# A hybrid decoder block in one launch: the second-half projection blocks move behind the mixer's step on TensorE, and their copy by one place

## Chip, cores and metric

One core of a Trainium2 chip runs the whole layer in one launch. The time is device microseconds of one execution. Three runs of the kernel before gave a median of 1879.44 us (1877.47 to 1879.7). The engines are TensorE (PE in the profile, its weight load PEld), VectorE (DVE), ScalarE (ACT), GpSimd (POOL) and SyncE (SP); a q behind a name means the engine's instruction queue.

## What is computed

512 tokens of width 1024, all in float32. The reference, cut down:

```
h = rms_norm(x, norm_mix_g)
p = h @ w_in                                  # q, k/v of three attention branches, gates, RWKV inputs
y_nsa  = nsa_mixer(q, kc, vc, ks, vs, kw, vw, gates, ...)   # 8 heads x 64, causal
y_rwkv = rwkv7_mixer(p_rwkv, mu, ...)         # p + (prev - p) * mu, then a recurrence over tokens
x = x + concat([y_nsa, y_rwkv]) @ w_out
h = rms_norm(x, norm_ffn_g)
# PEER: 8 heads, 16 experts per head and token out of 16384
experts, gates = top-16 of the sums of two top-16 lists of key scores
act = gelu(einsum('cd,ckd->ck', h, u[experts]))
x = x + einsum('ck,ckd->cd', act * gates, v[experts])
out = rms_norm(x, norm_final_g)
```

## The kernel before

Tokens are worked in four tiles of 128 (`t` = 0 to 3). An opening projects the first 256 tokens, runs the mixer for tile 0 and the first routings. Then comes one long loop that all engines walk in step: `n` = 0 to 33, of which 0 to 31 are (token tile, PEER head) pairs, and 16 ticks in each. A pair (n, tick) is called a place here, numbered 16n + tick. At every place VectorE does one dot product of a gathered row of `u` with `h` (`dot`, L1832) and a piece of the routing; GpSimd issues the gathers of `u` (L501) and of `v` (L512) in one fixed order, each into a ring of 8 slots: a gather of `u` waits until the dot product of 8 gathers ago has read its slot, and a gather of `v` until TensorE's weighted sum (`add_rows`, L1010, ticks 6, 10, 14 and 2) has read its slot.

Between these pieces the mixer of the next tile runs ahead. It is written as a generator on each engine (`before(t)`: `attention`, `recurrence`, `mixed`), 86 stages for a tile. `Ahead.until(n, tick)` advances it as far as `due` says: 86 stages over 94 places for tile 1, over 124 places for tiles 2 and 3. So most places have one stage of it and a few have none.

A second generator, `later_half`, projects the second 256 tokens (`project_later`), which tiles 2 and 3 need. It has 20 blocks, j = 0 to 19. Block j is due at place 4 + 6j (n 0 tick 4 to n 7 tick 6), with these parts:

- TensorE: 8 matmuls 128x256 (L597) into PSUM bank 6, or bank 7 while `mixed` holds bank 6.
- ScalarE: waits for them and copies the bank out (L1094, L1096, or L1098 and L1099). Three places later it issues the stores of the block and the load of the weights of block j + 2 (L1080, L1107, L1111, L1116).
- VectorE, for blocks 6 to 19 alone: mixes neighbouring tokens (L1535, L1537), which waits for the copy.

Bank 6 is also one of the three banks that `attention` and `recurrence` rotate through. `free(b)` makes TensorE wait until the last reader of bank b is done, and `held` notes who that is.

Other lines that the prediction names: L623 writes a head's attention scores, L1561 reads them on VectorE, both at one row per stage and through one bank. L632 and L635 transpose the probabilities into bank 6 and L1161 copies them out on ScalarE. L983 (`index_rows`, tick 0) needs L1817, the end of VectorE's routing. L989 (`weight_rows`, tick 2) needs L1860. In the recurrence L682 makes two small projections, L1193 is ScalarE's reader of both (two rounds of four instructions), L697 needs L1606, and L675 needs L1596.

Of the kernel before, what the change touches and what calls it, by code (L numbers as in the profile page):

```python
# [109 lines left out]
def flow(nc, K):  # L110
# [197 lines left out]
    def due_later(n, tick):  # L308

        return min(max((16 * n + tick - 4) // 3 + 1, 0), 2 * len(LATER))  # L310

    def later_bank(run):

        return B7 if run % K.STAGES > K.STAGES - 11 else B6
# [24 lines left out]
    with nc.Block() as block_:  # L339
# [183 lines left out]
        def _(pe):  # L523
# [66 lines left out]

            def project_later(ahead):
                for j, chunk in enumerate(LATER):
                    b = later_bank(ahead.run)
                    pe.wait_ge(w2_ring_in[j % 2], 16 * (j // 2) + 16)
                    free(b)
                    for c in range(DC):
                        mm = pe.matmul(ps[:, b, 0:HALF], ring2[:, j % 2, c, :], hT_b[:, c, :],  # L597
                                       start=(c == 0), stop=(c == DC - 1))
                    mm.then_inc(out2, 1)
                    held[b] = kept2, j + 1  # L600
                    yield
                    yield
# [421 lines left out]
            index_rows(0)  # L1024
            ahead = Ahead((stage for t in range(1, NT) for stage in before(t)), due)
            later_half = Ahead(project_later(ahead), due_later)
            for n in range(N + 2):
                for tick in range(16):
                    if tick == (0 if n else 2) and n + 1 < N:
                        index_rows(n + 1)  # L1030
                    if tick == 2:
                        if 2 <= n:
                            add_rows(n - 2, 3)
                        if 1 <= n <= N:
                            weight_rows(n - 1)
                    if tick in (3, 4) and n + 2 < N:
                        queries(n + 2, tick - 3)
                    if tick == 5 and n + 2 < N:
                        scores(n + 2)
                    if tick in (6, 10, 14) and 1 <= n <= N:  # L1040
                        add_rows(n - 1, (tick - 6) // 4)
                    later_half.until(n, tick)
                    ahead.until(n, tick)

        @block_.scalar
        def _(act):
# [33 lines left out]
                act.dma_start(ring2[:, j % 2, :, :].rearrange("p c n -> p (c n)"),  # L1080
                              K.w_ch[column[LATER[j]]]).then_inc(w2_ring_in[j % 2], 16)

            def project_later(ahead):
                for j, chunk in enumerate(LATER):
                    b = later_bank(ahead.run)
                    act.wait_ge(out2, j + 1)
                    if 1 <= j <= 2:
                        act.wait_ge(dup2_in, 64 * j)
                    elif 3 <= j <= 6:
                        act.wait_ge(q2_stored, 16 * (j - 2))  # L1090
                    elif j > 6:
                        act.wait_ge(mixed2, rw_later[chunk])
                    if chunk in (CKS, CKW):
                        ins = copy(st2[:, 0:HALF], ps[:, b, 0:HALF])  # L1094
                    elif chunk < CR:
                        ins = nc.scalar.mul(st2[:, 0:HALF], ps[:, b, 0:HALF], HD ** -0.5)  # L1096
                    else:
                        copy(st2[:, 0:1], edge[:, chunk - CR:chunk - CR + 1])  # L1098
                        ins = copy(st2[:, 1:HALF + 1], ps[:, b, 0:HALF])  # L1099
                    ins.then_inc(kept2, 1)  # L1100
                    yield
                    if chunk < CR:
                        act.wait_ge(kept2, j + 1)
                    if chunk in (CKS, CKW):
                        for g in range(2):
                            for half in range(2):
                                act.dma_start(K.kdup[half * HD:(half + 1) * HD, chunk - CKS, g, HALF:T],  # L1107
                                              st2[g * HD:(g + 1) * HD, 0:HALF]).then_inc(dup2_in, 16)
                    elif chunk < CR:
                        c = chunk - CQ  # L1110
                        act.dma_start(K.q_dram[2:4, :, c * P:(c + 1) * P].rearrange("t p n -> p t n"),  # L1111
                                      st2[:, 0:HALF].rearrange("p (t n) -> p t n", n=P)).then_inc(q2_stored, 16)
                    else:
                        c = chunk - CR
                        act.wait_ge(mixed2, rw_later[chunk] + 1)
                        act.dma_start(K.m_dram[2:4, :, c * P:(c + 1) * P].rearrange("t p n -> p t n"),  # L1116
                                      mx2.rearrange("p (t n) -> p t n", n=P)).then_inc(m2_stored, 16)
                    if j + 2 < len(LATER):
                        load_later(j + 2)
                    yield  # L1120
# [295 lines left out]
            keep_scores(1)  # L1416
            exps(0)
            ahead = Ahead((stage for t in range(1, NT) for stage in before(t)), due)
            later_half = Ahead(project_later(ahead), due_later)
            for n in range(N + 2):  # L1420
                if n and n < N and n % NH == 0:
                    bring_near(n // NH)
                for tick in range(16):
                    if tick == 2 and n == 0:
                        exps(1)
                    if tick == 1 and 1 <= n <= N:
                        tanh(n - 1)
                    if tick == 3 and n > NH and n % NH == 1:
                        finish(n // NH - 1, 0)
                    if tick in (3, 4) and 1 <= n <= N:  # L1430
                        if tick == 3:
                            keep_weights(n - 1)
                        blocks(n - 1, tick - 3)
                    if tick == 5 and n + 2 < N:
                        keep_queries(n + 2)
                    if tick == 6 and n + 2 < N:
                        keep_scores(n + 2)
                    if tick == 7 and n > NH and n % NH == 1:
                        finish(n // NH - 1, 1)
                    if tick == 14 and n + 2 < N:  # L1440
                        exps(n + 2)
                    later_half.until(n, tick)
                    ahead.until(n, tick)

        @block_.vector
        def _(dve):
# [78 lines left out]
                        ts(g, g, 0.5, 0.5, mul, add).then_inc(tok_kept, 1)  # L1525
                    yield

            def project_later(ahead):
                for j, chunk in enumerate(LATER):
                    if chunk >= CR:  # L1530
                        w, c = rw_later[chunk], chunk - CR
# [364 lines left out]
                route(0, part)  # L1896
            keep_rows(0)
            ahead = Ahead((stage for t in range(1, NT) for stage in before(t)), due)
            later_half = Ahead(project_later(ahead), due_later)
            for n in range(N + 2):  # L1900
                for tick in range(16):
                    if n < N:
# [11 lines left out]
                        best_keys(n + 2, tick - 6)  # L1914
                    if tick >= 11 and n + 2 < N:
                        route(n + 2, tick - 11)
                    later_half.until(n, tick)
                    ahead.until(n, tick)


def block_kernel(nc, x, vecs, w_ch, w_tok, pe_k, pe_v, w1_k, w1_v, w2_k, w2_v, lora_w, lora_a,
                 lora_g, w_out, g_ffn, wq_sk, peer_u, peer_v, g_fin, out):
    with ExitStack() as ctx:
# [42 lines left out]
        K.STAGES = STAGES  # L1966

        flow(nc, K)


# [62 lines left out]
```

## Time and profile before

| | |
|---|---|
| median of 3 runs | 1879.44 us |
| profiled execution, its own time | 1877.9 us |
| its span in the trace | 1876.2 us |
| PE / DVE / ACT / POOL busy | 68% / 61% / 26% / 53% |
| gathers of `u` and `v` | 73.3% of the 16 DMA engines' span |
| loop starts | about 276 us |

The span is the stretch from the first to the last instruction; 1.7 us of the execution's own time lie outside it. In the rows below a bracket at a row's end is idle time of the engine just before the row, and what ended it. DMA share is the mean busy share of the 16 DMA engines; values a little above 1 occur where all of them are occupied.

### The profile page before, as it was taken

How to read it: one execution, taken by the hardware profiler on the slowest of the kernel's cores; microseconds unless marked ns; L12 is line 12 of the kernel's file. 1: busy time of each engine (PE TensorE's matmuls, PEld its weight loads, DVE VectorE, ACT ScalarE, POOL GpSimd, SP SyncE). 2: the span in 40 equal slices, each digit the busy share in tenths (PEclk: the TensorE clock that was granted, in tenths of full speed). 3: DMA queues.
4: the chain of work that ended last, by engine and by line, in shares of the span. 5: the costliest groups of instructions: out<-in, count | busy, mean ns of one | idle time of the engine just before them, and what ended most of it. 6: DMA issues, size and time to landing. Idle time of an engine off the chain costs nothing.

```text
span 1876.2 us, 22134 instructions
## 1 busy us (share of the span) xinstructions
PE 1283.9 (68%) x7318; PEld 797.9 (43%) x7318; DVE 1143.9 (61%) x3184; ACT 486.1 (26%) x1554; POOL 988.2 (53%) x1075
## 2 busy tenths in 40 slices
PE   6999867986888788658875787578754435444333
PEld 5888645554675444326632344366421112222000
DVE  3434237566755677677766776878676666666650
ACT  1144312343112234333122354321221112111001
POOL 3000013465444565666656666666576666666773
PEclk9999876797979878778888798788787766566667
DMA  5430338898879999999999999999999999999996
GB/s 207 135 115 1 132 108 291 297 398 323 324 265 378 393 366 354 410 384 384 379 414 409 409 408 409 371 380 381 413 409 409 409 409 390 409 409 409 409 408 235
DMA packets 176000, 635.33 MB, mean 339 GB/s; under 512 B 20240, under 2 KB 26384, under 8 KB 174480
## 3 DMA queue, kind: packets, MB, share of 16 engines
q0 software_dynamic: 147456, 536.94, 73.3%
q1 hardware_dynamic: 18560, 79.73, 11.3%
q10 hardware_dynamic: 9872, 17.26, 2.5%
q8 instruction: 60, 0.98, 0.2%
q14 instruction: 52, 0.43, 0.1%
HBM read 626.11 MB, written 5.64 MB: 337 GB/s over the span
## 4 chain that ended last, share of the span: by engine, by line
DMA 21%; PE 16%; DVE 10%; POOL 8%; issue 5%; ACT 2%; POOLq 0%; ACTq 0%; DVEq 0%
DMA sb<-in_peer_v,sb 14%; DMA sb<-in_peer_u,sb 6%; PE ps L1010 6%; DVE sb L1832 5%; POOL sb L512 4%; POOL sb L501 4%; PE ps L965 3%; PE ps L715 2%; PE ps L623 1%; ACT sb L1376 1%; PE ps L973 1%; PE ps L707 0%; PE ps L842 0%; PE ps L841 0%; DVE sb L1591 0%
## 5 line engine op out<-in xcount | busy, mean ns | idle before, releaser
L501 POOL DMA_INDIRECT sb<-in_peer_u,sb x512 | 486.6, 950 | 463.8 <-DVE sb L1817 252.2
L1832 DVE CUSTOM_DVE_ANT_0 sb<-sb,ps 128x1024 f32<-128x1024 f32 x512 | 619.9, 1214 | 165.2 <-DMA sb<-in_peer_u,sb 163.8
L512 POOL DMA_INDIRECT sb<-in_peer_v,sb x512 | 486.0, 949 | 404.4 <-PE ps L1010 261.4
L1010 PE MATMUL ps<-sb 128*32 128x512 f32 x2048 | 356.0, 828 | 355.4 <-DMA sb<-in_peer_v,sb 355.3
L1010 PEld LDWEIGHTS ps<-sb 128*32 128x32 f32 x2048 | 72.4, 136 | 541.7 <-issue 538.1
L965 PE MATMUL ps<-sb 128*128 128x128 f32 x1024 | 157.4, 322 | 25.6 <-ACT sb L1368 19.4
L965 PEld LDWEIGHTS ps<-sb 128*128 128x128 f32 x1024 | 150.2, 235 | 35.1 <-issue 34.6
L715 PE MATMUL ps<-sb 128*128 128x128 f32 (+1 forms) x960 | 125.1, 287 | 0.6 <-DVE sb L1591 0.6
L715 PEld LDWEIGHTS ps<-sb 128*128 128x128 f32 x960 | 118.2, 201 | 12.8 <-issue 9.9
L1376 ACT ACTIVATE sb<-sb 128x32 f32<-128x32 f32 x512 | 112.8, 307 | 1.0
L1561 DVE CUSTOM_DVE_ANT_0 sb<-ps,sb 128x32 f32<-128x32 f32 (+4 forms) x96 | 37.0, 386 | 93.5 <-PE ps L623 56.2
L623 PE MATMUL ps<-sb 64*128 64x32 f32 (+4 forms) x192 | 74.1, 470 | 25.6 <-DVE sb L1561 25.3
L554 PE MATMUL ps<-sb 128*128 128x256 f32 x384 | 89.0, 392 | 2.6 <-DVE sb L1465 1.7
L1182 ACT COPY sb<-ps 128x512 f32<-128x512 f32 x76 | 44.4, 586 | 166.4 <-PE ps L675 55.6
L597 PE MATMUL ps<-sb 128*128 128x256 f32 x320 | 84.8, 425 | 1.1 <-DVE sb L1591 0.9
L554 PEld LDWEIGHTS ps<-sb 128*128 128x128 f32 x384 | 74.5, 196 | 15.5 <-issue 2.7
L597 PEld LDWEIGHTS ps<-sb 128*128 128x128 f32 x320 | 67.4, 216 | 20.6 <-issue 10.3
L928 PE MATMUL ps<-sb 128*128 128x512 f32 x128 | 66.2, 660 | 5.6 <-DMA sb<-in_w_out 4.7
L1591 DVE TENSOR_TENSOR sb<-ps,sb 128x512 f32<-128x512 f32 x56 | 36.7, 686 | 51.1 <-PE ps L715 27.4
L1161 ACT COPY sb<-ps 32x128 f32<-32x128 f32 (+4 forms) x96 | 35.0, 364 | 114.2 <-PE ps L635 89.3
L1749 DVE MAX8 sb<-sb 128x8 f32<-128x128 f32 x64 | 15.5, 283 | 71.9 <-ACT sb L1351 71.9
L1356 ACT ACTIVATE sb<-sb 128x16 f32<-128x16 f32 x32 | 9.9, 309 | 175.7 <-DVE sb L1796 175.7
(254 smaller groups left out, 1665.9 us busy)
## 6 DMA issues: line engine op xcount, KB each, us to landing
sb<-in_wq_sk SPq DMA_DIRECT2D x64, 576.0 KB, 7.7
sb<-in_w_out SPq DMA_DIRECT2D x8, 2048.0 KB, 10.9
sb<-in_w_ch SPq DMA_DIRECT2D x22, 512.0 KB, 4.4
sb<-in_w_ch ACTq DMA_DIRECT2D x20, 512.0 KB, 8.8
sb<-in_peer_u,sb POOLq DMA_INDIRECT x512, 8.9
sb<-in_peer_v,sb POOLq DMA_INDIRECT x512, 8.7
sb<-in_x SPq DMA_DIRECT2D x8, 512.0 KB, 7.3
sb<-mixed_rows SPq DMA_DIRECT2D x3, 896.0 KB, 9.3
```

Of the source, the lines that this page charges most:

```text
L501: pool.indirect_dma_start(u_ring[:, s, :], None, K.peer_u, bass.IndirectOffsetOnAxis(ap=idx[:, n % 4, j:j + 1], axis=0)).then_inc(u_in[s], 16)
L512: pool.indirect_dma_start(v_ring[:, s, :], None, K.peer_v, bass.IndirectOffsetOnAxis(ap=idxT[:, n % 4, g:g + 1], axis=0)).then_inc(v_in[s] ...
L554: mm = pe.matmul(ps[:, b, at:at + HALF], ring[:, i % 3, c, :], hT[:, c, :], start=(c == 0), stop=(c == DC - 1))
L597: mm = pe.matmul(ps[:, b, 0:HALF], ring2[:, j % 2, c, :], hT_b[:, c, :], start=(c == 0), stop=(c == DC - 1))
L623: pe.matmul(ps[:, BS, 0:width(t, br)], B.q[half, pair, :], keys_, start=True, stop=True).then_inc(score_out, 1)
L715: mm = pe.matmul(ps[:, BANK[f"{name}{g}"], c * n:(c + 1) * n], lhs[:, c, :], r_[:, c, :], start=True, stop=True)
L928: mm = pe.matmul(ps[:, B5 + half, :], yT[:, c, :], w_out[:, c, half * 512:(half + 1) * 512], start=(c == 0), stop=(c == DC - 1))
L965: mm = pe.matmul(ps[:, 4, s * P:(s + 1) * P], wq[:, s, c, :], h2T[:, c, :], start=(c == 0), stop=(c == DC - 1))
L1010: mm = pe.matmul(ps[32 * j:32 * j + 32, half, :], block[:, n % 2, 4 * j + q, :], v_ring[:, p % RING, half * 512:(half + 1) * 512], start=F ...
L1182: Ar.done(copy(dst, bank(BANK[name])), name)
L1376: b = f(block[:, n % 2, g, :], place[:, g % 4, :], ACT.Copy, scale=wT[:, g:g + 1])
L1832: ttr(out=u_ring[:, s, :], in0=u_ring[:, s, :], in1=flat(ps[:, 2:4, :]), scale=1.0, scalar=0.0, op0=mul, op1=add, accum_out=z[:, n % 2, j: ...
```

## The change

On TensorE the two calls at the end of a place swap: the mixer's stage comes first, then the block that is due at this place. On ScalarE the copy of the block (and the stores and the load) comes one place later, at the head of that place, before its other work. On VectorE the mix comes one place later too, and behind that place's mixer stage. The bank is now chosen by TensorE's generator and noted, so that ScalarE reads the same. Nothing is added or taken away.

```
+    later_banks = {}
...
             def project_later(ahead):                     # tensor
                 for j, chunk in enumerate(LATER):
-                    b = later_bank(ahead.run)
+                    b = later_banks[j] = later_bank(ahead.run)
...
+                    ahead.until(n, tick)                   # tensor, end of a place
                     later_half.until(n, tick)
-                    ahead.until(n, tick)
...
-            def project_later(ahead):                      # scalar
+            def project_later():
                 for j, chunk in enumerate(LATER):
-                    b = later_bank(ahead.run)
+                    b = later_banks[j]
...
                 for tick in range(16):                     # scalar
+                    later_half.until(n, tick - 1)
                     if tick == 2 and n == 0:
                         exps(1)
...
-                    later_half.until(n, tick)
                     ahead.until(n, tick)
...
-                    later_half.until(n, tick)              # vector
                     ahead.until(n, tick)
+                    later_half.until(n, tick - 1)
```

The lines of the kernel after are two higher than those of before from here on (L597 is L599, L1535 is L1537). Where no mixer stage falls on a block's place, the block keeps its position on TensorE: blocks 9, 11, 13, 15, 18 and 19. The other fourteen move.

TensorE around block 1 (place 10), in the attention of tile 1; a bracket names the semaphores that a row waits for. Before:

```order
L623 MATMUL ps<-sb 128x256 [waits score_kept] x2
L597 MATMUL ps<-sb 128x256 [waits later_kept,later_w_in1]
L597 MATMUL ps<-sb 128x256 x7
L623 MATMUL ps<-sb 128x32 [waits score_kept]
L632 MATMUL ps<-sb 32x128 [waits later_kept,prob_scaled]
L623 MATMUL ps<-sb 128x256 [waits score_kept]
L635 MATMUL ps<-sb 128x128 [waits probT_kept,prob_scaled]
```

TensorE at the same place, now:

```order
L625 MATMUL ps<-sb 128x256 [waits score_kept] x2
L625 MATMUL ps<-sb 128x32 [waits score_kept]
L634 MATMUL ps<-sb 32x128 [waits later_kept,prob_scaled]
L599 MATMUL ps<-sb 128x256 [waits probT_kept,later_w_in1]
L599 MATMUL ps<-sb 128x256 x7
L625 MATMUL ps<-sb 128x256 [waits score_kept]
L637 MATMUL ps<-sb 128x128 [waits later_kept,prob_scaled]
```

The score and the transpose of this place stand ahead of the block. The block waits for the reader of the transpose (`probT_kept`), and the next transpose for the block's copy (`later_kept`).

TensorE around block 7 (place 46, n 2 tick 14), in the recurrence of tile 1. Before:

```order
L1010 MATMUL ps<-sb 32x512 x7
L597 MATMUL ps<-sb 128x256 [waits recur_act_step,later_w_in1]
L597 MATMUL ps<-sb 128x256 x7
L675 MATMUL ps<-sb 128x128 [waits recur_dve_step]
L675 MATMUL ps<-sb 128x128 x3
L983 MATMUL ps<-sb 128x16 [waits idxT_kept,key_score_kept,route_step]
L675 MATMUL ps<-sb 128x128 [waits later_kept,recur_dve_step]
```

TensorE at the same place, now:

```order
L1012 MATMUL ps<-sb 32x512 x7
L677 MATMUL ps<-sb 128x128 [waits recur_dve_step]
L677 MATMUL ps<-sb 128x128 x3
L599 MATMUL ps<-sb 128x256 [waits recur_act_step,later_w_in1]
L599 MATMUL ps<-sb 128x256 x7
L985 MATMUL ps<-sb 128x16 [waits idxT_kept,key_score_kept,route_step]
L677 MATMUL ps<-sb 128x128 [waits later_kept,recur_dve_step]
```

The transpose L675 stands ahead of the block, and L983 directly behind it.

VectorE for the same block 7. Before:

```order
L1806 TENSOR_TENSOR sb<-sb 128x512 [waits route_step]
L1535 TENSOR_TENSOR sb<-sb 128x256 [waits later_m_stored,later_kept]
L1537 SCALAR_TENSOR_TENSOR sb<-sb 128x256 [waits later_shifted]
L1633 TENSOR_TENSOR sb<-sb 128x512 [waits recur_dve_step]
L1635 SCALAR_TENSOR_TENSOR sb<-sb 128x512 [waits recur_act_step]
L1832 ISA sb<-sb,ps 128x1024 [waits u_in7]
L1832 ISA sb 128x1
L1810 TENSOR_REDUCE sb<-sb 128x16 [waits route_step]
L1814 CAST sb<-sb 128x16 [waits u_used,route_step]
L1817 TENSOR_TENSOR sb<-sb 128x128 [waits idxT_out]
```

VectorE for block 7, now:

```order
L1808 TENSOR_TENSOR sb<-sb 128x512 [waits route_step]
L1635 TENSOR_TENSOR sb<-sb 128x512 [waits recur_dve_step]
L1637 SCALAR_TENSOR_TENSOR sb<-sb 128x512 [waits recur_act_step]
L1834 ISA sb<-sb,ps 128x1024 [waits u_in7]
L1834 ISA sb 128x1
L1812 TENSOR_REDUCE sb<-sb 128x16 [waits route_step]
L1816 CAST sb<-sb 128x16 [waits u_used,route_step]
L1819 TENSOR_TENSOR sb<-sb 128x128 [waits idxT_out]
L1537 TENSOR_TENSOR sb<-sb 128x256 [waits later_m_stored,later_kept]
L1539 SCALAR_TENSOR_TENSOR sb<-sb 128x256 [waits later_shifted]
```

The mix of block 7 stood ahead of a stage, a dot product (L1832) and the end of the routing (L1817); now it stands behind all three.

## Rows read from the trace of the kernel before

**Rows 1.** The page: busy share of the DMA engines in tenths, 40 slices of 46.9 us.

```profile
DMA  5430338898879999999999999999999999999996
```

**Rows 2.** Stretches n = 0 to 7: length, busy time by engine, clock, DMA share, GB/s.

```profile
276.00:330.00 54.00, 35.26 (x122) 24.78 (x122) 40.02 (x148) 15.79 (x56) 22.48 (x25) 0.63 0.82 296
330.00:386.00 56.00, 50.36 (x236) 31.48 (x236) 32.71 (x116) 21.99 (x85) 25.20 (x28) 0.83 0.84 307
386.00:446.00 60.00, 38.99 (x218) 23.75 (x217) 37.25 (x96) 23.42 (x71) 34.85 (x37) 0.81 0.97 377
446.00:505.00 59.00, 48.93 (x350) 37.90 (x350) 40.65 (x103) 14.95 (x42) 29.11 (x31) 0.87 0.88 323
505.00:579.00 74.00, 65.36 (x434) 49.04 (x434) 41.58 (x102) 11.95 (x40) 30.07 (x33) 0.84 0.78 283
579.00:637.00 58.00, 43.66 (x198) 24.67 (x198) 34.80 (x92) 14.36 (x40) 32.04 (x35) 0.88 1.02 405
637.00:684.00 47.00, 37.70 (x164) 20.09 (x164) 34.00 (x112) 15.68 (x57) 29.15 (x31) 0.74 1.01 394
684.00:736.00 52.00, 45.84 (x240) 27.41 (x238) 35.01 (x117) 22.67 (x76) 27.46 (x30) 0.86 0.88 327
```

**Rows 3.** Who waited for whom, 276 to 736 us: total, times, longest.

```profile
POOL sb L512 <- PE ps L1010: 108.0, 22, 11.2
ACT sb L1098 <- PE ps L597: 90.6, 13, 13.0
DVE sb L1535 <- ACT sb L1099: 69.8, 14, 8.5
POOL sb L501 <- DVE sb L1832: 58.9, 33, 11.6
```

**Rows 4.** TensorE in order of time, attention of tile 1: start, busy, row, [idle].

```profile
305.38 0.63 PE L623 MATMUL ps<-sb 64*128 64x32 f32 x2 [1.18 <-DVE sb L1561]
...
310.38 5.67 PE L597 MATMUL ps<-sb 128*128 128x256 f32 x16
...
321.45 1.22 PE L623 MATMUL ps<-sb 64*128 64x256 f32 x2 [3.04 <-DVE sb L1561]
...
340.69 0.40 PE L989 MATMUL ps<-sb 128*128 128x16 f32 x2 [2.03 <-DVE sb L1860]
...
368.13 0.70 PE L623 MATMUL ps<-sb 64*128 64x256 f32 x2 [2.04 <-DVE sb L1561]
...
379.84 0.41 PE L635 MATMUL ps<-sb 128*128 128x128 f32 x2 [0.56 <-ACT sb L1096]
```

**Rows 5.** TensorE in order of time, recurrence of tile 1.

```profile
411.59 1.16 PE L682 MATMUL ps<-sb 64*128 64x128 f32 x8 [2.16 <-ACT sb L1099]
...
416.78 2.07 PE L697 MATMUL ps<-sb 8*128 8x128 f32 x8 [2.83 <-DVE sb L1606]
...
437.90 3.72 PE L597 MATMUL ps<-sb 128*128 128x256 f32 x16
...
446.50 0.61 PE L983 MATMUL ps<-sb 128*128 128x16 f32 x2 [4.44 <-DVE sb L1817]
...
495.13 1.88 PE L675 MATMUL ps<-sb 128*128 128x128 f32 x8 [3.77 <-DVE sb L1596]
...
505.60 5.33 PE L597 MATMUL ps<-sb 128*128 128x256 f32 x16 [0.90 <-DVE sb L1591]
```

**Rows 6.** VectorE in order of time around block 7.

```profile
442.16 0.43 DVE L1535 TENSOR_TENSOR sb<-sb 128x256 f32<-128x256 f32 x1 [4.84 <-ACT sb L1099]
...
444.23 1.21 DVE L1832 CUSTOM_DVE_ANT_0 sb<-sb,ps 128x1024 f32<-128x1024 f32 x1
...
446.17 0.28 DVE L1817 TENSOR_TENSOR sb<-sb 128x128 f32<-128x128 f32 x1
```

**Rows 7.** ScalarE in order of time around block 6: one round of L1193.

```profile
412.78 1.14 ACT L1193 ACTIVATE sb<-ps,sb 128x128 f32<-128x128 f32 x4 [0.20 <-PE ps L682]
```

**Rows 8.** All matmuls of L597: least, median and greatest duration in ns.

```profile
L597 PE MATMUL ps<-sb x320: 378/379/796, 297.1 to 712.2; 128*128 128x256 f32 x160
```

More of the change, by code:

```diff
@@ L310, in due_later @@
         return min(max((16 * n + tick - 4) // 3 + 1, 0), 2 * len(LATER))
+    later_banks = {}
     def later_bank(run):
@@ L592, in project_later @@
                 for j, chunk in enumerate(LATER):
-                    b = later_bank(ahead.run)
+                    b = later_banks[j] = later_bank(ahead.run)
                     pe.wait_ge(w2_ring_in[j % 2], 16 * (j // 2) + 16)
@@ L1041, in _ @@
                         add_rows(n - 1, (tick - 6) // 4)
+                    ahead.until(n, tick)
                     later_half.until(n, tick)
-                    ahead.until(n, tick)
         @block_.scalar
@@ L1081, in load_later, with project_later @@
                               K.w_ch[column[LATER[j]]]).then_inc(w2_ring_in[j % 2], 16)
-            def project_later(ahead):
+            def project_later():
                 for j, chunk in enumerate(LATER):
-                    b = later_bank(ahead.run)
+                    b = later_banks[j]
                     act.wait_ge(out2, j + 1)
@@ L1418, in _ @@
             ahead = Ahead((stage for t in range(1, NT) for stage in before(t)), due)
-            later_half = Ahead(project_later(ahead), due_later)
+            later_half = Ahead(project_later(), due_later)
             for n in range(N + 2):
@@ L1423, in _ @@
                 for tick in range(16):
+                    later_half.until(n, tick - 1)
                     if tick == 2 and n == 0:
@@ L1441, in _ @@
                         exps(n + 2)
-                    later_half.until(n, tick)
                     ahead.until(n, tick)
@@ L1526, in project, with project_later @@
                     yield
-            def project_later(ahead):
+            def project_later():
                 for j, chunk in enumerate(LATER):
@@ L1898, in _ @@
             ahead = Ahead((stage for t in range(1, NT) for stage in before(t)), due)
-            later_half = Ahead(project_later(ahead), due_later)
+            later_half = Ahead(project_later(), due_later)
             for n in range(N + 2):
@@ L1916, in _ @@
                         route(n + 2, tick - 11)
-                    later_half.until(n, tick)
                     ahead.until(n, tick)
+                    later_half.until(n, tick - 1)
 def block_kernel(nc, x, vecs, w_ch, w_tok, pe_k, pe_v, w1_k, w1_v, w2_k, w2_v, lora_w, lora_a,
```

## The prediction

> **What bounds the kernel now.** I read the page first, then stretches of one n each, then the list of waits, and last the order of time around single blocks.
>
> The page's DMA row says that from the thirteenth slice on (563 us) the 16 DMA engines are nine tenths busy or more almost to the end, while slices 7 to 12, the start of the loop, hold eights and a seven [rows 1]. The loop's bytes are fixed, and behind n = 7 they flow as fast as they can. So time can be won only where the DMA engines still rest, and what is won there should stay won at the end. All twenty blocks lie in n = 0 to 7. There the DMA share is 0.82, 0.84, 0.97, 0.88, 0.78, 1.02, 1.01 and 0.88 [rows 2]. Unused DMA time, as length times (1 - share): 9.7, 9.0, 1.8, 7.1, 16.3, 0, 0 and 6.2 us, together 50 us. These are the caps of the sum below, stretch by stretch.
>
> Why do they rest? GpSimd issues all gathers in one order. In n = 0 to 7 it waited 108.0 us for TensorE's weighted sums to free a slot of `v` and 58.9 us for VectorE's dot products to free one of `u` [rows 3]. Both engines reach these pieces late because they walk in lockstep. ScalarE sat 90.6 us in front of thirteen of the blocks, and behind it VectorE sat 69.8 us in fourteen places, up to 8.5 us, waiting for the copy before it could go on to its stage and its next dot product [rows 3]. TensorE then waits for the VectorE that it held up itself: block 7 starts at 437.90 and runs 3.72 us, VectorE waits 4.84 us for its copy, ends the routing at 446.17 + 0.28, and TensorE idles 4.44 us in front of L983 [rows 5, 6].
>
> **The work itself.** The change adds no instruction. It moves fourteen blocks of 3.72 us on TensorE, twenty copies on ScalarE and fourteen mixes on VectorE. ScalarE's DMA issues (8 copies for L1107, 4 for L1111, 14 for L1116, 18 loads L1080) move by one place as well. The load of a block's weights is issued three places behind the block two earlier and is needed nine places later; now it is eight places. No row shows TensorE waiting for it, so this costs nothing; without that slack it would cost the landing. The stores are read by other tiles much later. GpSimd's and SyncE's own orders don't change.
>
> **Attention, blocks 0 to 5 (n = 0 to 2).** Scores go through one bank, so TensorE waits for VectorE's read at each stage. Behind block 1 it idled 3.04 us for that, behind block 3 2.04 us, and behind block 2 2.03 us for L989 [rows 4]. With the stage ahead of the block, VectorE reads the score while the block runs, and is ahead by the work of one place. A dot product alone is 1.21 us [rows 6]; with the piece of routing beside it I take 2.0 us for a place, and count 2.0 for each of the three: 6.0 us. Against it stands the new bank wait. The block now starts behind a transpose in the same bank, whose reader is ScalarE. The nearest row is the same handover the other way round, 0.56 us in front of L635 [rows 4]. That handover stays where it was, so I charge 0.56 once more for blocks 1 to 5: 2.8 us. Net 3.2 us, in stretches with a cap of 18.7.
>
> **Block 6 and 7 (n = 2).** Behind block 6 TensorE waited 2.16 us for its copy and then 2.83 us in front of L697 [rows 5]. Now L682 and its followers run first, the block fills the wait for L697, and both idles go: 5.0 us. But bank 6 is held by the second small projection, whose reader is the second round of L1193, 1.14 us a round [rows 7]; about one round is in the open, so 3.9 us. For block 7 the DVE wait of 4.84 us lies behind L1817 instead of ahead of it, so the idle of 4.44 us in front of L983 should go whole [rows 5, 6]. Together 8.3 us. The cap is what matters: this stretch has 1.8 us of DMA time left [rows 2]. I count 1.8.
>
> **Blocks 8 to 10 (n = 3, start of n = 4).** Block 8 now waits for the reader of the stage before it and had nothing to cover: -0.6 us, by the 0.56 of [rows 4]. Block 9 has no stage on its place and keeps its position on TensorE, but VectorE is free of its wait, and the 3.77 us in front of L675 [rows 5] should go: +3.8. Sum 3.2, cap 7.1. Block 10 stood behind a wait of 0.90 us [rows 5]; it now also waits for its own stage's reader, while no idle row stands behind it: -0.5.
>
> **Blocks 11 to 15 (n = 4, 5).** n = 4 has the most unused DMA time, yet TensorE is busy 65.4 of 74.0 us in it [rows 2]: it is short of work only for 8.6 us, and moving work gains little. Block 12 goes between the two products that end the recurrence; bank 6 is used on both sides, so a handover opens on each: -1.1 us. Blocks 11 and 13 don't move on TensorE. Blocks 14 and 15 lie at a DMA share of 1.02: 0. Together with block 10, n = 4 gives -1.6.
>
> **Blocks 16 to 19 (n = 6, 7).** n = 6 is full: 0. In n = 7 the last two blocks keep their position and VectorE alone is freed; of 6.2 us of cap I count 1.0.
>
> **Sum.** 3.2 + 1.8 + 3.2 - 1.6 + 1.0 = 7.6 us off 1877.9 us of the profiled execution, which is 1870.3. The three runs' median is 1.5 us above that execution, so 1871.8; rounded 1872 us, 0.4% faster.
>
> **Two rules of the skill.** TensorE's blocks run at either of two paces: a matmul of L597 takes 379 ns in the median and 796 ns at most [rows 8]. Block 7 took 3.72 us, blocks 1 and 10 took 5.67 and 5.33 us [rows 4, 5], and the second of these came right behind 0.90 us of idle. The mean granted clock in n = 0 was 0.63, in n = 4 0.84 [rows 2]: a mixture of 1.2 and 2.4 GHz. The Trainium skill ("TensorE: Matmul & The Clock Gate", HAM oscillation) says that idle gaps between bursts of matmuls send the clock back to its lower level. By it, closing gaps pays twice. From rows: each block that leaves the slow pace gives 1.6 to 1.9 us, and if that befell blocks 1, 2 and 10 and as much other work beside each of them, some 10 us more. My sum takes nothing of it.
>
> The other rule stands against the change. The Trainium skill ("Perfetto Trace Analysis", Identifying the Most-Contended Engine) holds that improving a kernel means improving the most contended engine. Here that is the DMA [rows 1], which the change leaves alone.
>
> **The rivals.**
>
> *The waits were only where the lateness showed; the DMA sets the time anyway.* For it: shares of 0.97 to 1.02 in three of the eight stretches, and 8.3 us of TensorE idle in n = 2 against 1.8 us of unused DMA. Then the gathers close the gap again: 1879.4, within 3.8 us.
>
> *The larger gain.* VectorE's 69.8 us of waits [rows 3] free dot products all along, the idles close in n = 0 to 4 without the openings that I charged, and the clock stays up: 7.6 + 2.8 + 1.1 + 1.1 + 0.5 for the openings, about 13 us, and half of the 10 us of the clock, about 18 us: 1862.
>
> *Slower: bank 6.* Fourteen blocks now sit right behind a stage, and up to thirteen of these wait for its reader. In the rows a handover is 0.56 us; where the reader is two rounds of L1193 it is 2.3 us [rows 4, 7]. TensorE is the busiest engine in n = 4 [rows 2]. If the idles behind the blocks were due to VectorE's own work (dot, routing) rather than to its wait, nothing is covered, and the openings stay: thirteen times 0.56 to 1.2 us is 7 to 15 us, say 1887. It decides from an opening of about 1.2 us a block, that is, when ScalarE is a whole round of work behind TensorE at the block. Also ScalarE's copy now stands ahead of the place's own work (L1345, L1368), which TensorE needs.
>
> **Chances and range.** Forecast as summed 0.54, larger gain 0.18, no difference 0.17, slower 0.11. The forecast's own spread reaches over the line of 0.2% (3.8 us, about what a measurement of this kernel can tell from no change) with a small part, so: faster 0.69, same 0.19, slower 0.12. The forecast's own range is 1866 to 1877. The range for 8 in 10 takes in most of the larger gain and the no-change case: 1859 to 1881.
>
> **What would show it.** In the profile after, the wait of VectorE's mix (L1537 there) for the copy (L1101) should fall from 69.8 us to under 20. The idle in front of L985 behind block 7 and of L677 behind block 9 should be under 1 us each. The block behind the attention stage should show an idle for L1163 of about half a microsecond, and some recurrence block one for a reader of 0.5 to 1.2 us. GpSimd's wait for L1012 should fall from 108.0 by some ten or more. The DMA share of n = 0, 1 and 3 should rise, and n = 8 should start 7 to 8 us earlier than now. The prediction is wrong if n = 8 starts as early as that and the end doesn't, since then what is won early isn't kept; or if the waits move off VectorE and the DMA share stays.

## The result and the profile after

The changed kernel takes 1855.36 us in the median (1849.45 to 1858.74, 4 runs) against 1878.45 us (1870.66 to 1879.7, 4 runs) beside it: ratio 0.9879 [0.9861, 0.9897], 23 us or 1.2% faster. Run again on another occasion it gave 1856.57 against 1877.73 us: 0.9897 [0.9874, 0.992]. The prediction was 1872 us in a range of 1859 to 1881. It had the sign and missed the size: 7.6 us foretold, three times as much found. The profiled execution took 1853.95 us with a span of 1852.2 us.

The page after, TensorE to GpSimd, then the DMA engines and what they moved in 40 slices (46.3 us each):

```profile
PE 1278.0 (69%) x7318; PEld 794.6 (43%) x7318; DVE 1144.5 (62%) x3184; ACT 486.2 (26%) x1554; POOL 987.6 (53%) x1075
...
DMA  5430238899989999999999999999999999999996
GB/s 210 137 117 1 101 113 297 314 411 336 351 301 381 391 391 409 392 380 409 380 413 409 409 409 409 368 380 385 413 409 409 409 409 390 409 409 409 405 409 237
```

Same instructions, same work. Slices 10 and 11, which held eights in [rows 1], are nines, and slice 12 went from a seven to an eight. Now the stretches n = 0 to 8 with the columns of [rows 2] (length, busy time of PE, PEld, DVE, ACT and POOL, clock, DMA share, GB/s):

```profile
276.00:329.00 53.00, 34.18 (x122) 23.91 (x122) 39.56 (x146) 16.34 (x59) 22.53 (x24) 0.64 0.85 294
329.00:379.00 50.00, 45.79 (x233) 29.14 (x233) 33.09 (x115) 21.49 (x83) 24.84 (x27) 0.90 0.91 335
379.00:436.00 57.00, 39.26 (x229) 23.90 (x227) 37.69 (x101) 23.80 (x72) 33.95 (x36) 0.82 1.01 398
436.00:492.00 56.00, 46.41 (x348) 35.98 (x345) 40.44 (x101) 15.16 (x42) 31.08 (x33) 0.91 0.90 335
492.00:564.00 72.00, 65.13 (x434) 49.17 (x434) 41.04 (x102) 11.96 (x40) 29.09 (x31) 0.86 0.82 304
564.00:621.00 57.00, 46.26 (x211) 26.51 (x215) 35.38 (x91) 14.36 (x40) 30.28 (x33) 0.85 1.01 402
621.00:667.00 46.00, 32.25 (x155) 17.91 (x148) 34.46 (x111) 15.19 (x57) 30.48 (x33) 0.84 1.02 400
667.00:715.00 48.00, 42.60 (x239) 25.96 (x239) 34.91 (x117) 22.62 (x76) 28.84 (x31) 0.93 1.00 391
...
715.00:755.00 40.00, 26.73 (x163) 14.54 (x167) 30.70 (x95) 15.80 (x54) 28.03 (x30) 0.80 1.03 409
```

The reader is to see three things. Taken at the first dot product of each n, n = 8 begins 20.8 us earlier (715.3 instead of 736.1), n = 9 begins 23.3 us earlier, and nothing is lost or won after that. Stretch by stretch the gain is 1.1, 6.0, 3.6, 2.9, 1.4, 1.3, 1.1, 4.1 and 2.6 us: almost everywhere, and not where the sum put it. And the granted clock rose where the gain is largest: 0.83 to 0.90 in n = 1, 0.86 to 0.93 in n = 7 [rows 2].

Who waits for whom, 276 to 715 us (total, times, longest), the same list as [rows 3]:

```profile
ACT sb L1100 <- PE ps L599: 92.1, 14, 13.4
POOL sb L514 <- PE ps L1012: 87.8, 20, 11.1
POOL sb L503 <- DVE sb L1834: 53.6, 33, 11.2
...
DVE sb L1537 <- ACT sb L1101: 22.7, 7, 7.1
```

VectorE's wait for the copy fell from 69.8 us to 22.7, GpSimd's for the weighted sums from 108.0 to 87.8. TensorE in order of time, around blocks 1 and 4 in the attention, 6, 7 and 9 in the recurrence (start, busy, row, idle in front):

```profile
313.97 5.74 PE L599 MATMUL ps<-sb 128*128 128x256 f32 x16 [0.44 <-ACT sb L1163]
319.64 0.70 PE L625 MATMUL ps<-sb 64*128 64x256 f32 x2
...
323.63 0.41 PE L625 MATMUL ps<-sb 64*128 64x32 f32 x2 [0.79 <-DVE sb L1563]
...
326.35 1.22 PE L625 MATMUL ps<-sb 64*128 64x256 f32 x2 [1.51 <-DVE sb L1563]
...
370.91 2.40 PE L599 MATMUL ps<-sb 128*128 128x256 f32 x10 [1.09 <-ACT sb L1163]
...
401.61 3.69 PE L599 MATMUL ps<-sb 128*128 128x256 f32 x16 [0.83 <-ACT sb L1195]
405.23 1.15 PE L699 MATMUL ps<-sb 8*128 8x128 f32 x8
411.13 1.93 PE L1012 MATMUL ps<-sb 128*32 128x512 f32 x7 [4.75 <-DMA sb<-in_peer_v,sb]
...
431.33 3.62 PE L599 MATMUL ps<-sb 128*128 128x256 f32 x16
434.78 0.29 PE L985 MATMUL ps<-sb 128*128 128x16 f32 x2
435.59 0.63 PE L677 MATMUL ps<-sb 128*128 128x128 f32 x4 [0.52 <-ACT sb L1101]
438.80 1.61 PE L709 MATMUL ps<-sb 64*128 64x128 f32 x11 [2.58 <-DVE sb L1640]
...
483.08 1.25 PE L677 MATMUL ps<-sb 128*128 128x128 f32 x8 [1.85 <-DVE sb L1598]
```

The idles of [rows 4, 5] behind block 1 (3.04 us), behind block 6 (2.16 and 2.83 us) and behind block 7 (4.44 us) are gone from their places. Openings of 0.44, 1.09 and 0.83 us in front of blocks 1, 4 and 6 are the price, and other idles have come in further on: 0.79 and 1.51 us for the score's reader behind block 1, 4.75 us behind block 6, where TensorE now waits for a gather of `v` before its weighted sum (no idle stood there before), and 2.58 us behind block 7. Over n = 0 to 8 TensorE idled 107.5 us before and 100.2 us after: 7.3 us less. But its busy time in these nine stretches fell as well, from 394.8 to 378.2 us, with the same instructions. Those 16.6 us are the part that was not in the sum. The trace of the second occasion repeats it: 99.4 us idle and 377.7 us busy in 477.1 us.

The same 32 matmul records of routing, directly behind the `weight_rows` of n = 1, show what that is. Before:

```profile
343.07 3.76 PE L965 MATMUL ps<-sb 128*128 128x128 f32 x16
...
349.57 3.16 PE L965 MATMUL ps<-sb 128*128 128x128 f32 x16
```

After:

```profile
339.81 0.40 PE L991 MATMUL ps<-sb 128*128 128x16 f32 x2 [1.08 <-DVE sb L1862]
...
341.94 3.65 PE L967 MATMUL ps<-sb 128*128 128x128 f32 x16 [0.38 <-ACT sb L1370]
...
347.11 2.05 PE L967 MATMUL ps<-sb 128*128 128x128 f32 x16
```

The idle ahead of them was 2.03 us before [rows 4] and is 1.08 us now. The first sixteen ran slowly both times, the second sixteen in 3.16 us and then in 2.05. The clock's records say why: before, the granted clock stood at 0.5 from 341.7 to 351.9 us, now from 342.0 to 345.4. How long TensorE stood at the lower of its two levels (1.2 GHz, a granted clock of 0.5) follows from the rows: length times 2 times (1 - clock). Over n = 0 to 8 that is 195 us before and 154 us after. By the trace TensorE was busy in 149 of the 195 us and in 111 of the 154; 38 us of work that no longer runs at half pace saves at most 19 us. The page's busy time of the whole span fell by only 5.9 us (1283.9 to 1278.0), since behind n = 8 TensorE was busy 11.0 us longer than before with the same work (647.2 to 658.2 us). That cost nothing there: the end kept its 23.3 us.

### The profile page after: what moved, and what is told of

Its sections match the earlier page's. It is cut to its first block, busy times and chain, and to the rows that moved or that the text cites. A ratio compares the mean times of both kernels' runs of the same rounds, so it can differ in the third digit from the quotient of the medians.

```text
span 1852.2 us, 22134 instructions
## 1 busy us (share of the span) xinstructions
PE 1278.0 (69%) x7318; PEld 794.6 (43%) x7318; DVE 1144.5 (62%) x3184; ACT 486.2 (26%) x1554; POOL 987.6 (53%) x1075
## 3 DMA queue, kind: packets, MB, share of 16 engines
q1 hardware_dynamic: 18560, 79.73, 11.4%
## 4 chain that ended last, share of the span: by engine, by line
PE 42%; DMA 21%; DVE 17%; POOL 9%; issue 7%; ACT 3%; ACTq 0%; SPq 0%; POOLq 0%; DVEq 0%
DMA sb<-in_peer_v,sb 13%; PE ps L1012 8%; DVE sb L1834 8%; DMA sb<-in_peer_u,sb 7%; PE ps L967 6%; PE ps L717 5%; POOL sb L514 4%; PE ps L556 4%; POOL sb L503 4%; PE ps L599 4%; PE ps L625 2%; PE ps L930 2%; PE ps L654 1%; PE ps L709 1%; PE ps L975 1%
## 5 line engine op out<-in xcount | busy, mean ns | idle before, releaser
L625 PE MATMUL ps<-sb 64*128 64x32 f32 (+4 forms) x192 | 74.1, 470 | 23.3 <-DVE sb L1563 23.0
L556 PE MATMUL ps<-sb 128*128 128x256 f32 x384 | 87.5, 387 | 2.1 <-DVE sb L1467 1.7
L599 PE MATMUL ps<-sb 128*128 128x256 f32 x320 | 81.8, 413 | 2.6 <-ACT sb L1163 1.7
L599 PEld LDWEIGHTS ps<-sb 128*128 128x128 f32 x320 | 65.0, 208 | 18.1 <-issue 8.4
L1593 DVE TENSOR_TENSOR sb<-ps,sb 128x512 f32<-128x512 f32 x56 | 36.6, 685 | 45.9 <-PE ps L717 26.3
L1598 DVE TENSOR_TENSOR sb<-ps,sb 128x512 f32<-128x512 f32 x56 | 37.9, 688 | 34.1 <-PE ps L717 32.9
```

The costliest lines, as they stand in the source:

```text
L556: mm = pe.matmul(ps[:, b, at:at + HALF], ring[:, i % 3, c, :], hT[:, c, :], start=(c == 0), stop=(c == DC - 1))
L625: pe.matmul(ps[:, BS, 0:width(t, br)], B.q[half, pair, :], keys_, start=True, stop=True).then_inc(score_out, 1)
```

## The experiments

Each ratio is against the kernel before on the same chip. What the expectations say of the theories is as it stood before each run. Three were weighed in the end. *Lateness*: VectorE's wait for the copy is what costs. *Placement*: the blocks of the kernel before stand on places where they meet idles, or where other work stands badly, and any other place is better. *Clock*: the idles between bursts of matmuls put TensorE at its lower level, and closing some of them gives back more than their length. In the expectations V stands for lateness, T for the block's order on TensorE (with the clock), S, L and O for kinds of placement, K for the clock and F for a floor below which n = 0 to 8 do not get.

**The change in its two parts.** VectorE's part alone, on the kernel before (one place later, behind the stage):

```
-                    later_half.until(n, tick)              # vector
                     ahead.until(n, tick)
+                    later_half.until(n, tick - 1)
```

> The kernel before with VectorE's mix alone moved (one place later, behind the mixer's stage); TensorE and ScalarE as before. Theory V (VectorE's 69.8 us of waiting for the copy held everything up): two thirds or more of the gain, 15 us or more, 1863 us or less. Theory T (TensorE's block now covers the readers of the stage, and its clock stays up): a small part, 0 to 7 us, and no gain at all in n = 0 and 1, since blocks 0 to 5 have no mix. The sum of the prediction would give about 5 us for it (block 7: 1.8 by the cap, block 9: 3.8).

Measured: 1865.21 us, 0.9935 [0.9917, 0.9952]. VectorE's wait fell to 20.8 us. In its stretches n = 1, 2 and 7:

```profile
330.00:386.00 56.00, 50.36 (x237) 31.49 (x236) 32.75 (x117) 21.98 (x85) 25.26 (x28) 0.84 0.84 308
386.00:443.00 57.00, 39.60 (x223) 24.36 (x222) 37.51 (x99) 23.68 (x72) 32.86 (x35) 0.82 0.97 380
...
678.00:725.00 47.00, 42.98 (x237) 25.58 (x236) 34.17 (x113) 22.22 (x75) 27.58 (x30) 0.91 0.99 385
```

n = 0 and 1 stay as they were (no mix stands in them), n = 2 loses 3.5 us and n = 7 4.3 us. About 12 us, all of it from n = 2 on: more than T allowed and less than V asked for.

The other part, TensorE's and ScalarE's, with the mix at its own place but behind the stage:

```
                     ahead.until(n, tick)                  # vector, on the kernel after
-                    later_half.until(n, tick - 1)
+                    later_half.until(n, tick)
```

> The changed kernel with VectorE's mix at the block's own place, but behind its stage, so not delayed by a place: TensorE's and ScalarE's part of the change. Theory T: two thirds or more of the gain stays, 1864 us or less, with n = 0 and 1 as short as in the changed kernel. Theory V: VectorE waits for the copy again at each of the fourteen blocks (some 3 to 4 us each), and less than a third of the gain stays, 1872 us or more.

Measured: 1872.48 us, 0.9974 [0.9963, 0.9985]; VectorE waits 66.4 us. Here n = 0 and 1 are 52.5 and 50.3 us long, as in the changed kernel, and there is next to no gain behind them. So the attention's gain (7 us by n = 2) comes from TensorE's order and most of the rest from VectorE's; apart they give 12 and 5 us, together 21 to 23, some 3 to 5 us more than their sum.

The swap on VectorE without the place:

```
+                    ahead.until(n, tick)                   # vector, on the kernel before
                     later_half.until(n, tick)
-                    ahead.until(n, tick)
```

> The kernel before with VectorE's mix at its own place, but behind the mixer's stage; TensorE and ScalarE as before. Theory V (what VectorE's wait costs is the dot product and routing of the next place that stand behind it): most of the wait stays, gain under 5 us, 1873 us or more, against 12.5 us for the mix a full place later. If it is the mixer's stage that was held up, the gain is nearly that of the full place, 1868 us or less.

Measured: 1880.52 us, 1.0019 [1.0005, 1.0032]. The wait fell to 48.9 us and nothing was gained by it. A wait that becomes shorter is no gain by itself.

The changed kernel with the mix two places later (`tick - 2`):

> The changed kernel with VectorE's mix two places later in place of one. In the changed kernel the mix still waits 22.7 us for the copy, in seven places. If those waits cost as the others did (12.5 us of gain for 49 us of wait taken away), taking them away gives some 5 us more, 1851 us. If what is left of the wait is hidden behind full DMA engines, it stays at 1856 us.

Measured: 1851.44 us, 0.9863 [0.9845, 0.988], VectorE's wait 11.4 us; the interval overlaps that of the change. Its stretches n = 2, 5 and 7 are the row to keep:

```profile
381.00:433.00 52.00, 36.35 (x214) 21.81 (x214) 36.15 (x95) 22.95 (x69) 31.28 (x33) 0.84 1.03 410
...
564.00:614.00 50.00, 39.38 (x182) 21.40 (x180) 32.90 (x86) 13.67 (x37) 26.31 (x28) 0.86 1.03 411
...
664.00:713.00 49.00, 44.58 (x236) 26.28 (x235) 35.51 (x119) 22.28 (x75) 31.73 (x35) 0.85 1.03 410
```

Full DMA engines read 1.03 and 410 GB/s. Next to that the 0.97 and 377 GB/s of n = 2 before [rows 2] were not full: this kernel takes 8 us out of that stretch, where the prediction had capped it at 1.8. It also moves fewer bytes in it (52 us at 410 GB/s are 21.3 MB, where 60 us at 377 GB/s were 22.6 MB) and more in the next.

**Places.** The order of the kernel before is kept in all three engines, and only the grid of the blocks is shifted:

```
-        return min(max((16 * n + tick - 4) // 3 + 1, 0), 2 * len(LATER))
+        return min(max((16 * n + tick - 5) // 3 + 1, 0), 2 * len(LATER))
```

> The kernel before, block ahead of the stage on all three engines, but every block due one place later (5 + 6j in place of 4 + 6j), where TensorE has none of its sums of rows to do. Theory S (the gain is that the block no longer stands next to a place's other TensorE work, and the stage ahead of it doesn't matter): most of the gain, 1864 us or less. Theories V and T both expect at most a third of it, since the block still delays its stage and VectorE still waits for the copy: 1871 us or more.

Measured: 1852.96 us, 0.9866 [0.9848, 0.9884], as fast as the change, with VectorE still waiting 51.4 us. Two places later (`- 6`), so that the blocks again stand on even places:

> The kernel before with every block due two places later (6 + 6j), so again on even places, where TensorE's sums of rows and ScalarE's weights stand. Theory S (what counts is that the block, its copy and its mix stay off the places with other work): no gain, 1871 to 1884 us. Theory L (any later place is better, since the blocks then meet other stages of the mixer): a gain like that of one place later, 1862 us or less.

Measured: 1853.05 us, 0.9871 [0.9854, 0.9889], with VectorE waiting 66.1 us. Odd against even is out, and lateness as the one cause is out too: the whole wait is still there and the whole gain is there as well. One place earlier (`- 3`):

> The kernel before with every block due one place earlier (3 + 6j). Places 5 + 6j and 6 + 6j gave 25 us each in the order of before. Theory O (4 + 6j is an unlucky grid against the mixer's stages and the routing, and its neighbours on both sides are better): 1862 us or less. Theory L (later is better): 1874 us or more.

Measured: 1858.73 us, 0.9895 [0.9871, 0.9919]. Of four neighbouring grids the one of the kernel before is the slow one, by 19 to 25 us. Do order and place add up? The changed kernel on `- 5`, the kernel before with VectorE's part on `- 5`, and the changed kernel on `- 5` with the mix two places later:

> The order of the changed kernel (block behind the stage, copy and mix one place later), but due at odd places (5 + 6j), so that copy and mix fall on even ones. Theory T (block behind its stage is the cause, wherever it stands): as good as the changed kernel, 1862 us or less. Theory S: the block's wait now stands next to the sums of rows again, more than half of the gain is gone, 1867 us or more.

> Block ahead of the stage at odd places (5 + 6j) on TensorE and ScalarE, VectorE's mix one place later and behind the stage. At 4 + 6j freeing the mix gave 12.5 us; at 5 + 6j the kernel is already at 1853 us with 51 us of waiting left. Theory F (a floor): 1850 to 1855 us. If the mix's wait costs by itself wherever it stands, another 5 to 12 us: 1848 us or less.

> The changed kernel due one place later (5 + 6j) and with the mix two places behind its block: all that helped, together. Theory F (n = 0 to 8 has a floor near 475 us in this program, with full DMA engines in five of its nine stretches): 1849 to 1853 us, no better than each alone. If the gains add up: 1846 us or less.

Measured: 0.9856 [0.9835, 0.9876], 0.9854 [0.9835, 0.9873] and 0.9886 [0.9868, 0.9904], that is 1851.26, 1852.95 and 1855.01 us. They don't: each way alone ends at the same level, where n = 0 to 8 take 475 to 478 us.

**Is TensorE on the path?** Each block's matmuls done twice, on the kernel before:

```
-                    for c in range(DC):
+                    for c in list(range(DC)) * 2:
```

> The kernel before with the eight matmuls of every block done twice (20 times 3.7 us more on TensorE, 74 us; the result is the same). If TensorE's work lies on the path all through n = 0 to 7, about 74 us more, 1952 us. Theory K with the clock kept up by the longer bursts, and full DMA engines in n = 2, 5 and 6 as cover: about half of it, 1910 to 1925 us.

Measured: 1941.97 us, 1.0347 [1.0331, 1.0363]. That is 65 us for 20 blocks of 3.72 us: 0.88 us for each us of matmul. Its stretches n = 2 and 5:

```profile
398.00:468.00 70.00, 52.10 (x292) 33.91 (x284) 37.44 (x99) 25.13 (x77) 35.60 (x37) 0.84 0.91 342
618.00:688.00 70.00, 55.68 (x246) 34.17 (x246) 34.89 (x89) 14.35 (x40) 32.32 (x35) 0.88 0.93 355
```

With three blocks' worth of work more (11.2 us) n = 2 went from 60 to 70 us and n = 5 from 58 to 70 [rows 2]. Two stretches that the prediction took for bound by the DMA charge nearly the full price of more work on TensorE. That is not what less idle brings: in n = 5 the change gained 1.3 us.

**Is the clock a cause?** The idles in front of `index_rows` (tick 0) and `weight_rows` (tick 2) are filled with matmuls of constants that nobody reads, for n = 1 to 8; nothing else moves. Four at each of the two places:

```
+            def filler(k):
+                b = later_bank(ahead.run)
+                free(b)
+                for _ in range(k):
+                    pe.matmul(ps[:, b, 0:256], K.ident, K.ndist[:, 0:256], start=True, stop=True)
...
+                    if tick == 0 and 1 <= n <= 8:
+                        filler(4)
...
+                        if 1 <= n <= 8:                   # tick 2, ahead of weight_rows
+                            filler(4)
```

> The kernel before, order untouched, with idle-filling work added on TensorE: at ticks 0 and 2 of n = 1 to 8, ahead of L983 and L989 where it waits for VectorE, four matmuls 128x256 of constants into the mixer's free bank, whose result nobody reads (64 matmuls, about 1.5 us a group at the full clock, 25 us in all). Theory K (three quarters of the gain is TensorE's clock: it spent 195 us of n = 0 to 8 at half clock before and 154 after, and every variant lies on that line): with work in place of idle the clock stays up, half-clock time falls below 180 us and the kernel gets faster, 1873 us or less, although work was added. If the clock is only a consequence of the better order, added work can't help: 1878 us or more.

Measured: 1877.88 us, 1.0001 [0.999, 1.0011]. The clock did rise, from 195 to 147 us at the lower level in n = 0 to 8. The fillers took 38.1 us, not the 25 of the expectation. The kernel's own matmuls took 369.2 us instead of 394.8, and the idle fell from 107.5 to 94.8 us: what the clock gave back went into the fillers. Alone this could speak for either side. The same filler on the changed kernel:

> The same filler in the changed kernel. All variants of the better order end at 1851 to 1857 us with n = 0 to 8 at 475 to 478 us, whatever they free, so theory F says that a floor is reached (full DMA engines): 1851 to 1858 us, though half-clock time falls. If the clock were still the bound there, it gains 5 us or more.

Measured: 1852.8 us, 0.9869 [0.985, 0.9887], no difference from the change that could be told; 107 us at the lower level instead of 154. Here too the fillers (36.6 us) took what the clock gave back: the kernel's own matmuls 351.5 us instead of 378.2, the nine stretches 472.8 us instead of 478.4. So this run doesn't show whether more clock alone would still pay there. Then the small filler, three matmuls at tick 2 alone, which fits into the idle that is there:

> The kernel before with filler at one place only: three constant matmuls 128x256 ahead of L989 at tick 2 of n = 1 to 8, where TensorE idled about 2 us for VectorE (1.2 us of work at the full clock, so it fits into the idle). The larger filler held the clock up but its own 25 us ate the gain. Theory K: n = 1 loses its half-clock stretch from 342 to 352 us and shortens by 2 us or more, and the kernel gets 3 us or more faster, 1874 us or less. If time doesn't follow the clock: same as before, 1877 us.

Measured: 1868.85 us, 0.9952 [0.9937, 0.9967]: 9 us faster with 24 more matmuls (48 records in the trace) and nothing taken away. The execution that was profiled was the slowest of its six, 1877.24 us, where the others took 1865.88 to 1872.26: its loop began 6.7 us later than before (282.9 us) and what lies behind n = 8 took 3.3 us more. Its n = 0 to 8 are 10.7 us shorter than before all the same, so the trace is read for these stretches alone. In n = 1, the filler and the work behind it:

```profile
345.15 1.56 PE L1032 MATMUL ps<-sb 128*128 128x256 f32 x6
347.26 0.40 PE L989 MATMUL ps<-sb 128*128 128x16 f32 x2 [0.55 <-DVE sb L1869]
...
349.39 2.02 PE L965 MATMUL ps<-sb 128*128 128x128 f32 x16 [0.38 <-ACT sb L1377]
...
352.92 2.05 PE L965 MATMUL ps<-sb 128*128 128x128 f32 x16
```

Both sixteens now run in 2.0 us, where they took 3.76 and 3.16; no record of the lower level lies between 341.4 and 372.1 us. L989 itself begins where it did, 10.97 us after the first dot product of n = 1 (10.98 before). The clock's row for n = 1 and n = 4 of this kernel:

```profile
336.00:388.00 52.00, 47.62 (x242) 29.44 (x242) 33.00 (x117) 21.97 (x85) 25.44 (x28) 0.92 0.91 337
508.00:578.00 70.00, 63.11 (x440) 47.54 (x440) 41.35 (x102) 11.94 (x40) 29.66 (x33) 0.90 0.82 299
```

0.83 became 0.92 and 0.84 became 0.90 [rows 2], and the two stretches are 4.3 and 3.7 us shorter. Without the filler's 1.56 us TensorE is busy 4.6 and 3.8 us less in them, so the gain there is the pace of its own matmuls. VectorE still waits 65.1 us for the copy. Over n = 0 to 8 the fillers took 14.5 us, the kernel's own matmuls 14.0 us less, and the idle fell by 11.2 us. The same filler on the best grid and order:

> The same with the small filler at tick 2 of n = 1 to 8. In the changed kernel the large filler brought 2 to 4 us by the clock. Theory K expects 2 to 4 us less than without it, 1847 to 1850 us; theory F the same time as without.

Measured: 1851.75 us, 0.9863 [0.9847, 0.9879]. That is 3 us under the kernel that it was added to, with overlapping intervals. None of these versions can be told from the others at about 1851 to 1855 us, and none is proved faster than the change itself; the lowest ratio, 0.9854, has an interval that overlaps the change's.

**Side by side**, n = 0 to 8 in the profiled executions (us; "lower level" is TensorE's time at 1.2 GHz, worked out as above from the clock's records):

| kernel | lower level | TensorE busy in it | length | ratio of the whole |
|---|---|---|---|---|
| before | 195 | 149 | 502.3 | 1 |
| swap on VectorE alone | 190 | 147 | 501.6 | 1.0019 |
| TensorE's and ScalarE's part | 187 | 137 | 494.6 | 0.9974 |
| VectorE's part | 175 | 131 | 488.9 | 0.9935 |
| grid `- 3` | 168 | 132 | 489.8 | 0.9895 |
| small filler | 160 | 124 | 491.6 | 0.9952 |
| large filler | 147 | 112 | 502.0 | 1.0001 |
| change, `- 5` | 155 | 115 | 476.1 | 0.9856 |
| change, mix two later | 157 | 112 | 474.9 | 0.9863 |
| the change | 154 | 111 | 478.4 | 0.9879 |
| grid `- 6` | 156 | 110 | 477.4 | 0.9871 |
| grid `- 5` | 148 | 109 | 476.4 | 0.9866 |
| change, `- 5`, mix two later | 148 | 103 | 475.8 | 0.9886 |
| grid `- 5`, VectorE's part | 144 | 98 | 475.1 | 0.9854 |
| change, `- 5`, mix two later, small filler | 141 | 95 | 473.1 | 0.9863 |
| large filler on the change | 107 | 70 | 472.8 | 0.9869 |

Down to about 115 us busy at the lower level the length falls with the second column; from there on the rows without filler lie within 4 us of each other. The rows with filler carry 14.5, 38.1, 12.5 and 36.6 us of added work (in the table's order), so they don't show that a floor is reached. The profiled executions of the grid `- 3` and of the small filler were 6.7 and 8.4 us above their medians. And the table is a comparison of kernels, not a proof of cause: more idle lengthens both columns. The cause is tested by the fillers alone.

## Why the prediction was wrong

**The step that failed: "My sum takes nothing of it."** The text had the mechanism, the two paces of [rows 8] and an amount (some 10 us), and left it out of the sum. It was the largest term: 16.6 of the 23.9 us by which n = 0 to 8 are shorter are TensorE's busy time, 7.3 are its idle time. This split is bookkeeping from two traces, and the second trace of the changed kernel gives 17.1 and 8.1 us. That the clock is a cause is shown by the small filler, which added work on TensorE alone and gave 9 us; that it is all of the 16.6 is not shown. The 7.6 us of the forecast and the 7.3 us of idle are near each other by luck, as the places below show. The Trainium skill ("TensorE: Matmul & The Clock Gate", HAM oscillation) says that idle gaps between bursts drop the clock. The traces agree: in n = 1 it fell behind idles of 2.03 and 1.08 us and not behind the 0.55 us that the filler left. "Pays twice" was an understatement: 7.3 us of idle closed, 16.6 us of pace regained.

**The caps.** "length times (1 - share)" took 1.0 for full. Full is 1.03 and 410 GB/s, so n = 2 had not 1.8 but 60 × (1 - 0.97/1.03) = 3.5 us left by its share, and by its 377 GB/s 60 × (1 - 377/410) = 4.8 us. It gained 3.6 us in the change and 7.9 with the later mix, so even that was no limit: some of the stretch's bytes moved into the next one. n = 5, 6 and 8, counted at nothing, gave 1.3, 1.1 and 2.6 us. The ninth slice, too, was a nine already [rows 1], and not one of the eights.

**Attention, n = 0 and 1.** Predicted 3.2 us with n = 2's first place, measured 1.1 + 6.0. The openings were as said (0.44 us, though 1.09 us once). The idles did not close for good: behind block 1 0.79 and 1.51 us came back, behind block 2 1.08 us stayed, and n = 0 had 18.7 us of idle before and 18.6 after. Of the 6.0 us in n = 1, 4.6 are TensorE's busy time (50.7 to 46.1) and 1.4 its idle.

**Blocks 6 and 7.** L699 no longer waits and L985 stands directly behind block 7, as described. But behind L699 TensorE ran into a gather of `v` that had not landed, 4.75 us, about as much as the 2.16 and 2.83 us that had closed. There the gain was taken back by the wait for a gather. The 4.44 us did not go whole: 0.52 and 2.58 us came back at the next two steps, the second in place of a 0.77 us wait before. The opening on bank 6 was 0.83 us, not a whole round of 1.14.

**Blocks 8 to 10, n = 3.** 3.2 us predicted, 2.9 measured. L677 behind block 9 kept 1.85 us of its 3.77; under 1 was predicted.

**n = 4.** A loss of 1.6 us predicted, a gain of 1.4 measured. The openings came (0.56 and 0.65 us in front of what follows blocks 10 and 12), but busy and idle time still fell, by 0.5 and 0.9 us. So the rule that a busy engine is short of idle, hence little to gain, holds for idle alone.

**n = 7.** 1.0 us predicted, 4.1 measured: clock 0.86 to 0.93, TensorE busy 45.8 to 42.3 us, idle 6.2 to 5.6.

**Right:** GpSimd's wait down by more than ten (20.2 us), DMA share of n = 0, 1 and 3 up (0.82, 0.84, 0.88 to 0.85, 0.91, 0.90), and what is won before n = 9 stays won. VectorE's wait was to fall under 20 us and fell to 22.7. n = 8 began 20.8 us earlier instead of 7 to 8.

**The rivals.** "DMA sets the time" would have given 1879.4 us and falls by the time itself, though at one place, behind block 6, a gather did take the gain back. "Slower, bank 6": openings of 0.44 to 1.09 us occur, below the 1.2 us from which it was to decide. "The larger gain" (1862) had the clock in it, but at 5 us, where 16.6 us of pace were found, and idles without openings at 13 us, where 7.3 were. The rule of the Trainium skill ("Perfetto Trace Analysis", Identifying the Most-Contended Engine) as the prediction read it, by the busy share of the whole span, would have made the time 1879; 1855 was measured without touching the DMA. Stretch by stretch it fares better: behind n = 8, where the DMA share is 1.00 in the mean, no more was gained.

**Left open.** Why the grid `- 4` of all four is the slow one. VectorE's wait isn't the answer (66.1 us of it in a fast kernel). That the fast kernels spend 27 to 47 us less at the lower level is shown; which placement of which block does it wasn't traced, nor how much of the 23 us the clock gives by itself. So the gain of this change is in part luck of the old grid: as much was to be had by one digit.

## What to carry to other kernels

Before counting a closed idle at its own length, look at the pace of the matmuls behind it: where the granted clock of a stretch is below 1 and TensorE is on the path, put busy time at the lower level into the sum as a term of its own. Take "full" for the DMA engines from a stretch that is surely full (here 1.03 and 410 GB/s), and ask for the price of more work on an engine by doubling a part of it, not by its occupancy; what less idle brings is another question. When a hand-laid grid is moved, run its neighbours, since an order may only be better because the old place was bad.

## What was not expected of the hardware

Useless work made the kernel faster: three matmuls of constants (1.56 us where the clock was up) in a wait of about 2 us, at eight places, took 9 us off (0.9952 [0.9937, 0.9967]). Four at each of two places an n raised the clock further, took 38.1 us themselves and gave nothing (1.0001 [0.999, 1.0011]). And a shift of twenty blocks by one place in either direction, with everything else untouched, is worth 1.0 to 1.3%.
